# A hybrid decoder layer on eight cores: x given a second time by channels, 1/rms applied behind the products, and the decays' columns beside the stick values'

## The chip, the cores and the metric

The kernel runs on the 8 cores of one Trainium2 chip. Each core computes the output of its own 128 tokens; to do so it computes the recurrences over all 1024 positions of a window that ends with them (what lies ahead of the first token is zero). The cores don't exchange anything. The metric is the device time in microseconds of the slowest core.

## The reference

One pre-norm layer with D = 1024, a SwiGLU block and a last RMSNorm, all in float32. What matters here is its head:

```python
h = rms_norm(x, norm1)                       # x / sqrt(mean(x*x) + 1e-6) * gain, per token
proj = h @ w_in                              # one combined projection
(sb_q, sb_k, sb_v, dn_qkv, dn_z, dn_a, dn_b, hg_q, hg_f, hg_i, hg_g) = split(proj)
sb_o = stick_breaking_attention(...)         # 4 heads x 64
dn_qkv = silu(causal_depthwise_conv(dn_qkv)) # 4 taps, 3 x 512 channels
dn_g = -exp(a_log) * softplus(dn_a + dt_bias); dn_beta = sigmoid(dn_b)
dn_o = gated_delta_rule(...)                 # 4 heads x 128, a triangular solve per 128 tokens
hg_o = hgrn2_recurrence(...)                 # 4 heads, 64 x 64 states
x = x + concat(norms and gates of the three) @ w_out
return rms_norm(x + swiglu(rms_norm(x, norm2)), final_norm)
```

## The kernel before

**Halves and products.** The window is worked through in two halves of 512 tokens (`th` 0 and 1). In each half TensorE computes a list of products, `PRODUCTS`, of the normalised x with pieces of w_in. The kinds are AB (the 8 columns of the decays dn_a and dn_b), K, V and Q (the delta rule's keys, values and queries, 4 pieces of 128 channels each, which go through the short convolution), SK and SV (the sticks' keys and values), F and HI (the HGRN2 gates and inputs), and SBQ, HGQ, Z, G for the core's own tokens. Full precision is reached by splitting both operands in a rounded high part and a low remainder and adding three products (lines 1505 to 1507 by channels with 512 tokens as columns, 1558 to 1560 by tokens with 256 channels as columns).

**Ahead of a product.** Tiles of 128 tokens of x are loaded in order; ScalarE sums the squares and takes the root (`norm_stats`, lines 575 and 576), VectorE inverts it and applies 1/rms and the gain (`norm_scaled`, 999 to 1001), TensorE turns the tile with eight transposes (`norm_turn`, 1476), ScalarE writes the high part (`norm_high`, 589) and VectorE the low one (`norm_low`, 1006). Weights go through a ring of four slots: SyncE's queue loads a slot once the product that used it is done (`ring_load`, 298), ScalarE rounds it (`split_high`, 595), VectorE subtracts (`split_low`, 469; the first four on GpSimd). `splits_after` says which slots are split when a product's result has been taken.

**Behind a product.** ScalarE takes the result out of one of two banks (`take_dense`, 603 to 640). For a K or V piece VectorE then runs the four taps (`convolve`, 1051 for the first and 1053 for the other three), ScalarE takes the sigmoid (`conv_gate`, 696) and GpSimd multiplies (`swish`, 480). From the decays come the running sums (`decay_parts`, `decay_logs`, `decay_rates`, `decay_pe` on TensorE at 1577, `decay_totals`), which go to memory and come back spread over all partitions (`store_decays`, `load_decays`, `apart` at 1062). Each K head then gives a matrix (`key_key`, `scaled_keys`). When all four are there, `substitute` (1098 and 1099) inverts 32 x 32 blocks on VectorE in 31 steps of two operations; the blocks are stored, loaded in another layout (`store_inverses`, `load_inverses`, SyncE's queue) and combined on TensorE (`level_32` at 1605, `level_64`), after which the chunk loop of the delta rule runs in between the next half's products.

**Order.** The order of the work on each engine is written out by hand in the blocks `sync`, `gpsimd`, `scalar`, `vector` and `tensor`; each engine and SyncE's queue work strictly in that order, and semaphores tie them together. `product(e, name, (k, f), ...)` puts f behind the k-th eighth of a product. SyncE's queue has the ring's loads, the decays' and blocks' stores and loads, and the weights of the later stages in one row. After the second half come the output projection and the SwiGLU block in 11 steps (from about 373 us on), whose weights are loaded as their pages come free.

## Time and profile before

| | us |
|---|---|
| median of 2 runs | 504.57 (503.15 and 506.0) |
| the profiled execution | 503.64 |
| its span on the slowest core (core 3) | 501.9 |
| spans of the eight cores | 492.0 to 501.9 |
| TensorE / its weight loads, busy | 448.3 / 383.9 |
| VectorE / ScalarE / GpSimd, busy | 353.0 / 257.5 / 76.6 |

The span runs from the first to the last instruction; 1.7 us lie around it. "Busy" of TensorE counts overlapping matmuls at modelled ends, so that it says that TensorE has work in hand, not that it is at its peak. Three stages stand out in the timelines: the first half up to the inverses (0 to 153 us), the second half with the chunk loop (to about 373 us), and the output projection with the SwiGLU block.

### The profile page before, as it was taken

What the parts mean: (1) busy time and instruction counts of PE and PEld (TensorE: products, weight loads), DVE (VectorE), ACT (ScalarE), POOL (GpSimd) and SP (SyncE); (2) the same over time, 40 slices, a digit from 0 to 9 for tenths busy, and PEclk for the clock granted to TensorE, in tenths of its full rate; (3) what the DMA queues carried; (4) which work ended last, traced back from release to release, by engine and by line L of the source; (5) the groups of instructions that cost most, each with busy time, mean ns of one, the idle gap of its engine ahead of it and who ended that gap; (6) DMA issues with size and microseconds to landing.
All of it is one profiled execution on the core that took longest, in us unless ns stands there. A gap on an engine that the chain in (4) does not pass through costs nothing.

```text
span 501.9 us, 7781 instructions; the slowest of 8 cores (492.0 to 501.9 us)
## 1 busy us (share of the span) xinstructions
PE 448.3 (89%) x3017; PEld 383.9 (76%) x3017; DVE 353.0 (70%) x605; ACT 257.5 (51%) x441; POOL 76.6 (15%) x90
## 2 busy tenths in 40 slices
PE   1898979999956998989998789999998999999994
PEld 1686858798935786867886677998853999999993
DVE  1788686598964565876899967157476788778874
ACT  4688654632643063574532582333443876467553
POOL 7262231050000111211322113023101000000000
PEclk9999988999996999999999999599998888888898
DMA  6822421323135023122613230249979999899301
GB/s 225 298 68 64 153 78 43 101 68 127 42 66 183 19 66 127 42 75 94 161 52 126 78 86 3 84 122 340 361 254 316 323 321 330 295 340 338 140 2 42
DMA packets 26805, 75.95 MB, mean 151 GB/s; under 512 B 13760, under 2 KB 13840, under 8 KB 22032
## 3 DMA queue, kind: packets, MB, share of 16 engines
q1 hardware_dynamic: 26768, 75.45, 46.3%
q8 instruction: 24, 0.39, 0.3%
q14 instruction: 13, 0.11, 0.1%
HBM read 73.33 MB, written 2.11 MB: 150 GB/s over the span
## 4 chain that ended last, share of the span: by engine, by line
PE 56%; DVE 24%; ACT 8%; DMA 5%; issue 5%; SPq 2%; DVEq 0%; ACTq 0%
PE banks L1871 7%; PE banks L1872 7%; PE banks L1873 7%; DVE pages L1099 4%; PE banks L1505 4%; PE banks L1506 4%; PE banks L1507 4%; DVE area L1098 4%; DVE ring_l L469 4%; PE banks L1857 3%; DVE area L1053 2%; DMA pages<-in_x 2%; PE banks L1540 2%; PE banks L1656 2%; DMA pages<-decay_rows 1%
## 5 line engine op out<-in xcount | busy, mean ns | idle before, releaser
L1505 PE MATMUL banks<-act_h,ring_h 128*128 128x512 f32 (+1 forms) x200 | 82.8, 414 | 2.5 <-ACT area L632 2.3
L1506 PE MATMUL banks<-act_l,ring_h 128*128 128x512 f32 (+1 forms) x200 | 78.2, 391 | 0.0
L1507 PE MATMUL banks<-act_h,ring_l 128*128 128x512 f32 (+1 forms) x200 | 78.0, 390 | 0.0
L1505 PEld LDWEIGHTS banks<-act_h,ring_h 128*128 128x128 f32 x200 | 38.9, 194 | 11.8 <-ACT area L632 2.9
L1507 PEld LDWEIGHTS banks<-act_h,ring_l 128*128 128x128 f32 x200 | 38.7, 193 | 8.1
L1506 PEld LDWEIGHTS banks<-act_l,ring_h 128*128 128x128 f32 x200 | 39.0, 195 | 6.1
L1053 DVE SCALAR_TENSOR_TENSOR area<-area 128x512 f32<-128x512 f32 (+1 forms) x60 | 40.6, 677 | 2.1
L469 DVE TENSOR_TENSOR ring_l<-ring_plain,ring_h 128x1024 fp32r<-128x1024 f32 x28 | 34.1, 1221 | 11.4 <-ACT ring_h L595 11.1
L1558 PE MATMUL banks<-ring_h,act_h 128*128 128x256 f32 x128 | 38.7, 302 | 3.4 <-ACT area L640 3.4
L595 ACT ACTIVATE ring_h<-ring_plain 128x1024 fp32r<-128x1024 f32 x32 | 33.6, 1054 | 9.9 <-DMA ring_plain<-in_w_channels 9.9
L1559 PE MATMUL banks<-ring_l,act_h 128*128 128x256 f32 x128 | 37.0, 289 | 0.0
L1560 PE MATMUL banks<-ring_h,act_l 128*128 128x256 f32 x128 | 37.0, 289 | 0.0
L1871 PE MATMUL banks<-pages_rounded 128*128 128x256 f32 x96 | 29.8, 311 | 0.0
L1558 PEld LDWEIGHTS banks<-ring_h,act_h 128*128 128x128 f32 x128 | 25.3, 198 | 5.5 <-ACT area L640 3.8
L1872 PE MATMUL banks<-pages_rounded 128*128 128x256 f32 x96 | 29.3, 306 | 0.0
L1099 DVE TENSOR_TENSOR pages<-pages,area 64x31 f32<-64x31 f32 (+15 forms) x62 | 27.5, 444 | 2.1
L696 ACT ACTIVATE area<-area 128x512 f32<-128x512 f32 (+1 forms) x20 | 11.3, 567 | 29.0 <-DVE area L1053 28.8
L1559 PEld LDWEIGHTS banks<-ring_l,act_h 128*128 128x128 f32 x128 | 25.3, 198 | 0.1
L1560 PEld LDWEIGHTS banks<-ring_h,act_l 128*128 128x128 f32 x128 | 25.3, 197 | 0.0
L480 POOL TENSOR_TENSOR act_plain<-area 128x512 f32<-128x512 f32 (+1 forms) x8 | 7.4, 930 | 112.3 <-ACT area L696 112.3
L1098 DVE TENSOR_TENSOR area<-pages 64x31 f32<-64x31 f32 (+15 forms) x62 | 22.6, 364 | 1.8
L480 POOL TENSOR_TENSOR area<-area 128x512 f32<-128x512 f32 x8 | 11.6, 1452 | 74.2 <-ACT area L696 74.2
(338 smaller groups left out, 1157.3 us busy)
## 6 DMA issues: line engine op xcount, KB each, us to landing
ring_plain<-in_w_channels SPq DMA_DIRECT2D x28, 512.0 KB, 3.7
ring_plain<-in_w_tokens SPq DMA_DIRECT2D x18, 512.0 KB, 4.5
ring_plain<-in_w_down SPq DMA_DIRECT2D x6, 1024.0 KB, 6.7
pages<-in_w_up SPq DMA_DIRECT2D x5, 1024.0 KB, 11.3
act_plain<-in_w_gate SPq DMA_DIRECT2D x5, 1024.0 KB, 9.3
pages<-in_x SPq DMA_DIRECT2D x8, 512.0 KB, 9.1
act_plain<-in_w_out SPq DMA_DIRECT2D x2, 2048.0 KB, 17.2
pages<-in_w_gate SPq DMA_DIRECT2D x3, 1024.0 KB, 8.2
```

Of the source, the lines that this page charges most:

```text
L469: signal(e.tensor_tensor(whole_, ring_plain[:, 1, r % NR], ring_h[:, r % NR].bitcast(F32), ALU.subtract), "first_low" if r < NR else "ring ...
L1053: ins = e.scalar_tensor_tensor(out=dst, in0=raw[:, n % 2, tap:tap + width], scalar=cw[:, tap, ch:ch + 1], in1=dst, op0=ALU.mult, op1=ALU.add)
L1098: settle(e, e.tensor_tensor(tmp, column, row, ALU.mult), "dve_own")
L1099: ins = e.tensor_tensor(below, below, tmp, ALU.subtract)
L1505: e.matmul(to[:, cols], wh[:, k, :], act_h[:, half, k, cols], start=(k == 0), stop=False, skip_group_check=True)
L1506: e.matmul(to[:, cols], wh[:, k, :], act_l[:, half, k, cols], start=False, stop=False, skip_group_check=True)
L1507: mm = e.matmul(to[:, cols], wl[:, k, :], act_h[:, half, k, cols], start=False, stop=(k == KT - 1), skip_group_check=True)
L1558: e.matmul(part, act_h[:, th, k, cols], wh, start=(k == 0), stop=False)
L1559: e.matmul(part, act_h[:, th, k, cols], wl, start=False, stop=False)
L1560: mm = e.matmul(part, act_l[:, th, k, cols], wh, start=False, stop=(k == KT - 1))
L1871: e.matmul(dst, xh, wh, start=start, stop=False, skip_group_check=True)
L1872: e.matmul(dst, xl, wh, start=False, stop=False, skip_group_check=True)
```

## The change

x is passed in a second time, `x_turned`, laid out by channels: [half, 128 channels, 8 groups, 512 tokens]. With it:

- the transposes of x (`norm_turn`) and their copies are gone. In the first half the split operand is x times the gain, without 1/rms (`x_high` on ScalarE, `x_low` on VectorE, 8 pieces of 128x512 each). Squares and roots are still taken from x by tokens. 1/rms is spread over partitions by a product of ones with a diagonal (`spread_rms`) and copied out (`take_rows`), and each K, V, SK and F product of the first half is multiplied by it on VectorE (`scale`); SV and HI, which lie by tokens, get it as ScalarE's scale;
- in the second half x by channels is normalised in place on VectorE (`normalise`, 8 of 128x512) and then split (`y_high`, `y_low`, 4 of 128x1024);
- AB is gone as a product: its 8 columns stand behind the 256 of SV (264 columns a matmul, slots of 1056 elements), with one product for each 128 tokens. SV comes first in both halves: in the first one in four banks at once as x arrives (`first_values`), in the second between HI of the first half and K;
- the first tap of each convolution is on ScalarE (`first_tap`);
- the first two ring slots' low parts are made on VectorE instead of GpSimd, and norm1, the taps, dt_bias and a_log come in one small load.

```diff
 @@ sync @@
-            e.dma_start(xs[0], x_rows[:, 0, :]).then_inc(sem("x_loaded0"), 16)
-            e.dma_start(gain_row, a["norm1"][0].partition_broadcast(P)).then_inc(sem("gain_loaded"), 16)
-            for n in range(1, 4):
+            e.dma_start(small, a["small"]).then_inc(sem("small_loaded"), 16)
+            load_turned(e, 0, 0)
+            ring_load(e, 0)
+            load_turned(e, 0, 1)
+            load_turned(e, 0, 2)
+            ring_load(e, 1)
+            load_turned(e, 0, 3)
+            for n in range(4):
                 load_x(e, n)
...
             ring_load(e, 2)
             ring_load(e, 3)
+            for n in range(4, NT):
+                load_x(e, n)
+            for c in range(4):
+                load_turned(e, 1, c)
...
-                for kind, h, what in (("K", 2, "store decays"), ("K", 3, "load decays"), ("V", 2, "blocks"), ("F", 1, "inverses"), ("HI", 1, "")):
+                for kind, h, what in ((("K", 1, "store decays"), ("K", 2, "load decays"), ("V", 2, "blocks"), ("HI", 1, "inverses")),
+                                      (("K", 2, "store decays"), ("K", 3, "load decays"), ("V", 2, "blocks"), ("F", 1, "inverses"), ("HI", 1, "")))[th]:
 @@ helpers @@
+        def x_high(e, k):
+            signal(e.activation(act_h[:, 0, k, :], xT[0][:, k, :], ACT.Copy, scale=gain_1[:, k:k + 1]), "act_high")
+        def x_low(e, k):
+            signal(e.scalar_tensor_tensor(out=act_l[:, 0, k, :], in0=xT[0][:, k, :], scalar=gain_1[:, k:k + 1], in1=act_h[:, 0, k, :].bitcast(F32), op0=ALU.mult, op1=ALU.subtract), "act_low")
+        def normalise(e, k):
+            signal(e.scalar_tensor_tensor(out=v, in0=v, scalar=gain_1[:, k:k + 1], in1=rstd_rows[1], op0=ALU.mult, op1=ALU.mult), "normalised")
+        def y_low(e, c):
+            signal(e.tensor_tensor(act_l[:, 1, ks, :], xT[1][:, ks, :], act_h[:, 1, ks, :].bitcast(F32), ALU.subtract), "act_low")
+        def scale(e, name):
+            signal(e.tensor_tensor(dst, src, rstd_rows[0], ALU.mult), "scaled")
+        def spread_rms(e, th):
+            signal(e.matmul(bank(6), ones, diagonal, start=True, stop=True), "spread_rms")
 @@ convolve @@
-            settle(e, e.tensor_scalar(dst, raw[:, n % 2, 3:3 + width], cw[:, 3, ch:ch + 1], None, ALU.mult), "dve_own")
 @@ scalar, first half @@
+            split_high(e, 2)
             split_high(e, 3)
+            for i in range(HT):
+                take_dense(e, ("SV", 0, i))
+            unit_splits(e, ("K", 0, 0))
+            decay_logs(e, 0)
+            square(e, HT)
+            tap(e, ("K", 0, 0))
...
+            root_mean(e, 1)
             conv_gate(e, ("K", 0, 1))
 @@ vector, first half, from V 2 on @@
+            scale(e, ("V", 0, 2))
+            lows(e, "V", 0, 2)
+            for k in range(4, 6):
+                normalise(e, k)
             convolve(e, ("V", 0, 2))
             stage_values(e, 0, 1)
+            for k in range(6, 8):
+                normalise(e, k)
+            scale(e, ("V", 0, 3))
+            lows(e, "V", 0, 3)
+            substitute(e, 0, 0, 4)
             convolve(e, ("V", 0, 3))
             stage_values(e, 0, 2)
+            y_low(e, 0)
+            y_low(e, 1)
+            scale(e, ("F", 0, 0))
+            lows(e, "F", 0, 0)
+            substitute(e, 0, 4, 8)
+            y_low(e, 2)
+            y_low(e, 3)
             stage_values(e, 0, 3)
+            scale(e, ("F", 0, 1))
...
 @@ tensor @@
-            for n in range(HT - 1):
-                norm_turn(e, n)
...
-            product(e, ("AB", 0, 0))
-            norm_turn(e, HT)
-            product(e, ("K", 0, 0), (5, lambda: ab_turn(e, 0)))
+            first_values(e)
+            product(e, ("K", 0, 0), (1, lambda: spread_rms(e, 0)))
+            product(e, ("K", 0, 1), (5, lambda: decay_pe(e, 0)))
+            product(e, ("K", 0, 2))
+            product(e, ("K", 0, 3), (1, lambda: spread_rms(e, 1)))
             product(e, ("V", 0, 0), (5, lambda: key_key(e, 0, 0)))
...
-            product(e, ("AB", 1, 0))
+            for i in range(HT):
+                product(e, ("SV", 1, i))
```

## Rows read from the trace of the kernel before

**Rows 1.** The page: busy time by engine, and the chain that ended last by engine.
```profile
PE 448.3 (89%) x3017; PEld 383.9 (76%) x3017; DVE 353.0 (70%) x605; ACT 257.5 (51%) x441; POOL 76.6 (15%) x90
...
PE 56%; DVE 24%; ACT 8%; DMA 5%; issue 5%; SPq 2%; DVEq 0%; ACTq 0%
```

**Rows 2.** Groups by line, 0 to 141 us, VectorE: count | busy us, mean ns | idle before.
```profile
L469 DVE TENSOR_TENSOR ring_l<-ring_plain,ring_h 128x1024 fp32r<-128x1024 f32 x14 | 17.0, 1223 | 1.4 <-ACT ring_h L595 1.3
L1001 DVE SCALAR_TENSOR_TENSOR pages<-pages,area 128x1024 f32<-128x1024 f32 x8 | 14.9, 1861 | 0.3
...
L1006 DVE TENSOR_TENSOR act_l<-banks,act_h 128x1024 fp32r<-128x1024 f32 x8 | 9.8, 1220 | 4.9 <-ACT act_h L589 4.9
...
L1051 DVE TENSOR_SCALAR area<-area 128x512 f32<-128x512 f32 x8 | 3.9, 485 | 4.1 <-ACT area L613 4.1
L1139 DVE TENSOR_TENSOR pages<-banks,area 128x512 f32<-128x512 f32 x4 | 2.7, 685 | 0.0
```

**Rows 3.** Groups by line, 0 to 141 us, TensorE, same columns.
```profile
L1476 PE MATMUL banks<-area,pages 128*128 128x128 f32 x64 | 11.1, 330 | 13.0 <-POOL area L442 10.4 <-DVE pages L1001 2.5
L1527 PE MATMUL banks<-act_h,ab_hl 128*16 128x256 f32 (+1 forms) x24 | 8.0, 350 | 0.0
L1528 PE MATMUL banks<-act_l,ab_hl 128*8 128x256 f32 (+1 forms) x24 | 7.9, 345 | 0.0
```

**Rows 4.** Waits of TensorE, 0 to 150 us: total us, times, longest.
```profile
PE banks L1476 <- POOL area L442: 10.4, 1, 10.4
...
PE banks L1577 <- DVE area L1024: 2.3, 1, 2.3
```

**Rows 5.** Windows: length, busy by engine, granted clock, DMA share, GB/s.
```profile
2.00:15.00 13.00, 3.71 (x16) 3.14 (x16) 3.70 (x5) 6.38 (x13) 8.67 (x24) 1.00 0.84 280
17.50:24.00 6.50, 6.50 (x42) 5.13 (x41) 4.65 (x4) 2.02 (x4) 2.36 (x1) 1.00 1.01 361
147.50:153.00 5.50, 0.05 (x2) 0.05 (x4) 0.00 (x0) 0.00 (x0) 0.00 (x0) 0.83 0.54 88
153.00:159.00 6.00, 5.57 (x73) 4.40 (x73) 2.64 (x3) 3.33 (x6) 0.00 (x0) 0.59 0.69 255
```

**Rows 6.** Timeline of ScalarE: start us, us, what, idle before and its releaser.
```profile
42.77 1.28 ACT L662 ACT_TABLE_LOAD   x1
44.06 0.23 ACT L662 ACTIVATE area<-area 128x32 f32<-128x32 f32 x1
...
155.20 1.06 ACT L595 ACTIVATE ring_h<-ring_plain 128x1024 fp32r<-128x1024 f32 x1 [8.08 <-DMA ring_plain<-in_w_channels]
```

**Rows 7.** Timeline of VectorE, first half.
```profile
36.47 2.33 DVE L1053 SCALAR_TENSOR_TENSOR area<-area 128x512 f32<-128x512 f32 x3
...
55.78 2.33 DVE L1053 SCALAR_TENSOR_TENSOR area<-area 128x512 f32<-128x512 f32 x3
62.13 2.29 DVE L1062 TENSOR_TENSOR pages<-pages,area 128x2048 f32<-128x2048 f32 x1 [4.03 <-DMA pages<-decay_rows]
...
97.09 0.49 DVE L1051 TENSOR_SCALAR area<-area 128x512 f32<-128x512 f32 x1 [2.21 <-ACT area L613]
...
121.33 2.36 DVE L469 TENSOR_TENSOR ring_l<-ring_plain,ring_h 128x1024 fp32r<-128x1024 f32 x2 [1.28 <-ACT ring_h L595]
...
139.95 0.18 DVE L1099 TENSOR_TENSOR pages<-pages,area 64x31 f32<-64x31 f32 x1
```

**Rows 8.** Timeline of the SyncE queue around the end of the first half.
```profile
150.86 0.96 SPq L298 DMA_DIRECT2D ring_plain<-in_w_channels  x2
```

**Rows 9.** Timeline of VectorE, second half.
```profile
261.82 1.23 DVE L469 TENSOR_TENSOR ring_l<-ring_plain,ring_h 128x1024 fp32r<-128x1024 f32 x1
...
284.54 0.18 DVE L1099 TENSOR_TENSOR pages<-pages,area 64x31 f32<-64x31 f32 x1
```

**Rows 10.** Timeline of TensorE: first inverses' product, and after the second substitution.
```profile
152.95 1.28 PE L1605 MATMUL banks<-area,pages 32*32 32x32 f32 x40 [5.46 <-DMA pages<-blocks_tt]
...
287.40 0.42 PE L1558 MATMUL banks<-ring_h,act_h 128*128 128x256 f32 x1 [3.37 <-ACT area L640]
```

More of the change, by code:

```diff
@@ L16 @@
 EPS = 1e-6
+HEADS, TAPS = 4, 4
 NEG = -1e30
@@ L594, in split_high, with first_tap, tap @@
                 e.wait_ge(sem("dense_done"), LAST_USE[r - NR] + 1)
-            signal(e.activation(ring_h[:, r % NR], ring_plain[:, 1, r % NR], ACT.Copy), "ring_high")
+            slot = (slice(None), r % NR, slice(0, RING[r][0].shape[1]))
+            signal(e.activation(ring_h[slot], ring_plain[:, 1][slot], ACT.Copy), "ring_high")
+        def first_tap(e, name, src, width):
+            n = CONV_AT[name]
+            kind, th, h = name
+            wait(e, "swished", n - 1)
+            if kind == "V" or n >= 2 and CONVS[n - 2][0] == "V":
+                wait(e, "v_turned", sum(1 for c in CONVS[:max(n - 1, 0)] if c[0] == "V"))
+            ch = {"Q": 0, "K": DNH, "V": 2 * DNH}[kind] + h
+            return e.activation(cv[:, n % 2, 0:width], src, ACT.Copy, scale=cw[:, 3, ch:ch + 1])
+        def tap(e, name):
+            taken(e, name)
+            signal(first_tap(e, name, raw[:, CONV_AT[name] % 2, 3:], HALF), "tapped")
         def take_dense(e, name):
@@ L1045, in convolve @@
             width = P if kind == "Q" else HALF
-            e.wait_ge(sem("taken"), INDEX[name] + 1)
-            wait(e, "swished", n - 1)
-            if kind == "V" or n >= 2 and CONVS[n - 2][0] == "V":
-                wait(e, "v_turned", sum(1 for c in CONVS[:max(n - 1, 0)] if c[0] == "V"))
+            if th == 0:
+                e.wait_ge(sem("tapped"), n + 1)
+            else:
+                taken(e, name)
             dst = cv[:, n % 2, 0:width]
-            settle(e, e.tensor_scalar(dst, raw[:, n % 2, 3:3 + width], cw[:, 3, ch:ch + 1], None, ALU.mult), "dve_own")
             for tap in range(2, -1, -1):
@@ L1249, in _ @@
-            norm_scaled(e, HT + 2)
+            e.wait_ge(sem("small_loaded"), 16)
+            x_low(e, 0)
+            x_low(e, 1)
+            split_low(e, 0)
+            for k in range(2, 6):
+                x_low(e, k)
+            split_low(e, 1)
+            x_low(e, 6)
+            x_low(e, 7)
+            inverse_root(e, 0)
+            take_rows(e, 0)
+            decay_parts(e, 0)
+            scale(e, ("K", 0, 0))
+            decay_rates(e, 0)
+            lows(e, "K", 0, 0)
             convolve(e, ("K", 0, 0))
-            decay_parts(e, 0)
@@ L1399, in _ @@
             take_scores(e, 1)
-            e.wait_ge(sem("taken"), len(PRODUCTS))
+            e.wait_ge(sem("taken"), takes["taken"])
             e.wait_ge(sem("mix_gains"), 16)
@@ L1547, in product @@
                 ready(r)
-                mm = by_channels(dst, th, r, LAST_TILES if name == ("K", 0, 0) else slice(0, HALF))
+                mm = by_channels(dst, th, r, slice(0, HALF))
+            elif kind == "SV":
+                if i == 0:
+                    e.wait_ge(sem("act_low"), KT + 4)
+                    for r in units:
+                        ready(r)
+                for k in range(KT):
+                    wh, wl = value_columns(k)
+                    xh, xl = (v[:, 1, k, i * P:(i + 1) * P] for v in (act_h, act_l))
+                    e.matmul(dst[:, 0:SBW + NAB], xh, wh, start=(k == 0), stop=False)
+                    e.matmul(dst[:, 0:SBW + NAB], xh, wl, start=False, stop=False)
+                    mm = e.matmul(dst[:, 0:SBW + NAB], xl, wh, start=False, stop=(k == KT - 1))
+                    if k < KT - 1:
+                        after(k)
             else:
@@ L1850, in _ @@
             e.wait_ge(sem("out_w_loaded"), 32)
-            e.wait_ge(sem("taken"), len(PRODUCTS))
+            e.wait_ge(sem("taken"), takes["taken"])
             mix_turn(e, 0)
```

502 lines of the change are left out of this document (249 added, 253 removed).

## The prediction

> **What bounds the kernel now.** I read the page first. TensorE has work in hand for 89% of the span, yet the chain that ended last lies on it for only 56% and on VectorE for 24% [rows 1]: there are stages where VectorE sets the time and TensorE's queue is merely kept filled. So the next view was the waits of TensorE up to 150 us. They are few: 10.4 us for the first transposes and 2.3 us for the decays, in the third eighth of K 2 [rows 4]. Read alone, that says that every column taken from TensorE is time gained. The timelines say otherwise. VectorE's substitution of the first half ends at 140.1 us (139.95 plus 0.18) [rows 7]. Its blocks must go to memory and back before the first combining product, for which TensorE idles 5.5 us and which starts at 152.95 [rows 10]. That is 12.8 us after the substitution, and the chunk loop of the second half hangs on it. TensorE's products between V 3 and there are filling. The second half repeats it: its substitution ends at 284.7 [rows 9], and TensorE, idle 3.4 us, goes on at 287.4 when ScalarE has turned the blocks and then taken F 1 [rows 10]. The two substitutions set the stages; the question is when each ends after the change.
>
> **TensorE's part, gained on paper.** Gone are 64 transposes of 128 columns, the AB products (24 and 24 matmuls up to 141 us) [rows 3], and in exchange SV has 264 columns for 256. Warm transposes start some 0.1 us apart (330 ns is one's length, not the spacing), so the five warm tiles are about 4 us; AB is about 8, since its two groups of 8.0 and 7.9 us overlap; the wider SV costs 3% of 23 us, 0.7. The two products that spread 1/rms are about 0.9 each, estimated from 512 plain float32 columns against 128 in a transpose. Net about 10 us. Moved ahead of K are the first half's SV (11.5 us), ahead of the second half's K the other 11.5. This work has been hidden under the substitutions; I book nothing for it unless TensorE becomes last.
>
> **The front: loads.** Ahead of the ring's fifth load (K 2's weights) SyncE's queue now has 4 turned pieces, 2 slots of 0.54 MB, x's 8 tiles, 2 slots of K 0 and K 1, and 4 turned pieces of the second half: 10.6 MB; with K 2's and K 3's weights 11.6 MB. In the first 15 us the kernel before moves 3.64 MB (13 us at 280 GB/s), then 361 GB/s while loads are packed [rows 5]. So the last of it lands at 15 + 8.0 MB / 361 GB/s = 37 us; at 280 GB/s throughout it would be 43, at 361 throughout 34. ScalarE stands in `unit_splits` of K 0 until then, with the decays' logarithms, the squares of the second half and the first tap of K 0 behind it. The same standstill is in the trace, 8.1 us before ScalarE's copy at 155.2 for weights queued behind the inverses' transfers [rows 6, 8].
>
> **The first half's chain.** After 37.2: the copy 1.0, two table loads of 1.3 with three small functions, so the logarithms are ready near 41.4, the sums' input on VectorE near 41.9 (TensorE has stood in K 1's sixth eighth since about 35), then two subtractions of 1.14 (1223 ns long, started 1.14 apart [rows 2]), and K 0's three taps start at 44.2. Before they start at 36.47 [rows 7]: +7.7 us. The four convolutions keep their spacing (6.0, 6.9 and 6.4 us before, and what is put in their gaps, the scaling and one `normalise`, fits). K 3's would end at 58.1 + 7.7 = 65.8; before, VectorE then waits 4.0 us for the decays until 62.13 [rows 7], a wait that is used up. `apart` starts **3.7 us late**. Up to V 2 VectorE gets scalings of V 0, SK 0, V 1 and SK 1 and two `normalise`, 6 x 0.6 us, where it has two idles of over 4 us now; I book zero, and V 2's product ends at 96.4 + 3.7 = 100.1. If those idles weren't there, up to 3.6 us would be added.
>
> The root of the second half now stands between two sigmoids on ScalarE: two more table loads. A load takes 1.28 us here, and the function behind it starts 1.29 after it [rows 6]; that is 2.6 us, inside K 1's stretch where ScalarE leads, and part of the 7.7's spacing. The Trainium skill, "ScalarE: Activation LUTs" (What ACT_TABLE_LOAD costs), gives about 2.66 us for every switch, drain included: by that the two would be 5.3 and the sum 2.7 us higher; the row decides for 1.28.
>
> From the end of V 2 to the end of the substitution VectorE needs 43.7 us now. Added: scaling of V 2, V 3, F 0 and F 1, 4 x 0.6 (685 ns for a 128x512 operation out of a bank, started 0.6 apart); four `normalise`, 4 x 0.64; four `y_low`, 4 x 1.14; one more ring slot to subtract before the end (7 for 6), 1.14: 10.7 us [rows 2]. Taken away: two first taps, 1.0; the hand-over by ScalarE before V 2's taps, 0.7; idles that fill up, 1.28 [rows 7] and 0.9 of the 4.1 before first taps [rows 2]. Net +6.8: the substitution ends near 150.7, **10.5 us late**. The eight normalising and eight subtracting operations that go (1861 and 1220 ns [rows 2]) lie before 53 us, where VectorE had idle time, so they give back nothing here; their room is taken by `x_low`, four of the `normalise` and the scalings.
>
> **The second half.** The inverses arrive 12.8 us after the substitution as before, and the stage up to V 3 has the same products; AB's filling lay in TensorE's wait. First taps on ScalarE move 0.5 us from one engine to the other in the same chain: zero. Between V 3 and the end of the second substitution VectorE loses two of three ring subtractions (SV has none there any more; one of them at 261.82 [rows 9]) and one tap: -2.8 us. TensorE reaches F 1 earlier but waits for VectorE's stick scan, then as before for ScalarE. What follows is unchanged.
>
> **Sum**: 503.64 + 3.7 + 6.8 - 2.8 = 511.3 us, against the profiled execution, which lies 0.9 below the median of the two runs. I predict 511. Two per cent is 10 us, about what a measurement of this kernel can tell from no change.
>
> **Rivals.**
> - *Columns pass through.* If VectorE's idles take up the added work and TensorE is last, the 10 us of columns are gained, with some of the filling: 492 us. For it: the short list of waits [rows 4]. Against it: the 5.5 us of idle just where the inverses come [rows 10]. It needs the substitution to end by 130. 8%.
> - *Late loads and a slow clock.* At 280 GB/s the ring's sixth load lands at 43 instead of 37, +6, and TensorE's stand in K 1 and again before the inverses grows past 6 us. After the 5.5 us of idle its granted clock is 0.59 for 6 us [rows 5], some 2.5 us lost. Together 503.6 + 7.7 + 6 + 2.5 = 520. It decides as soon as K 3's weights land after 40 us. 25%, as above 514.7. By the Trainium skill, "TensorE: Matmul & The Clock Gate" (What's actually happening), an idle array falls back to 1.2 GHz and a busy one is released to 2.4; the trace agrees at 153 us, and by that rule each new stand costs again.
> - *The front wins.* Loads at 400 GB/s put K 3's weights at 31 us; then `apart` starts on time, and half of the added 6.8 us sinks into idles: 503.6 + 3.4 - 2.8 = 504. 22%.
> - *It doesn't do what it says*, if SV's first products waited for all of x by channels and K still began at 31 us: the late chain stays, so this ends at my forecast, and is held in it.
>
> **Numbers.** Forecast 45% (506 to 515), front wins 22%, late loads 25%, columns 8%. Faster than 494.5: 8%. Slower than 514.7: the late loads and a small part of the forecast's upper end, 27%. Within: 65%. The range 500 to 519 leaves out the columns' rival and the end of the late loads.
>
> **What would show it.** In the new profile: ScalarE idle for a load before the copy for K 2, until 35 to 38 us; TensorE idle 6 us or more before the decays' sums, near 42; K 0's taps at 44; `apart` without a wait, near 66; the last substitution step near 150 and the first combining product 13 us behind; the second substitution's end about 8 us later than 284.7. A first substitution that ends before 142 would make the prediction wrong at `y_low` and `normalise`; a start of K 0's taps before 40, at the loads.

## The result, and the profile after

The changed kernel takes 529.07 us (median of 11 runs) where the kernel before takes 503.57 (10 runs, the two of the front among them): the ratio is 1.0497, with a 95% interval of 1.0465 to 1.0530. It is 5% slower; the prediction was 511 us, with 519 as its upper end. Ratios here and below leave out executions in which one half of the chip ran at a lower clock; of e1 only one was left, so it has none.

The profiled execution's spans are 516.3 to 526.5 us on the eight cores, for 492.0 to 501.9 before. Its page, busy times and chain as in [rows 1]:

```profile
PE 443.0 (84%) x2876; PEld 376.6 (72%) x2876; DVE 352.3 (67%) x604; ACT 265.5 (50%) x451; POOL 76.4 (15%) x88
...
PE 52%; DVE 26%; ACT 9%; DMA 7%; issue 5%; SPq 1%; DVEq 0%; ACTq 0%
```

TensorE has 5 us less in hand, and the span is 25 us longer; the chain lies on TensorE for 52% (56% before) and on VectorE for 26% (24%). The waits of TensorE up to 190 us (us in total, times, longest), to be held against [rows 4]:

```profile
PE banks L1669 <- DVE ring_l L483: 13.2, 1, 13.2
PE banks L1678 <- DVE area L1097: 8.9, 1, 8.9
PE banks L1713 <- DVE area L1183: 8.8, 1, 8.8
PE banks L1691 <- DVE pages L1150: 7.4, 3, 5.9
PE banks L1707 <- DMA pages<-blocks_tt: 3.8, 1, 3.8
```

Three of them are new in size: 8.9 us for the decays' sums (2.3 before), 8.8 for the copy `level_x32` behind the first combining product (1.7 before), 5.9 for the matrix of head 0 (3.3 before).

**The front.** Windows (length, busy time of each engine with its count, granted clock, DMA share, GB/s), as in [rows 5]:

```profile
2.00:15.00 13.00, 1.76 (x8) 1.79 (x9) 4.40 (x6) 5.21 (x9) 8.36 (x24) 1.00 0.96 256
15.00:25.00 10.00, 10.00 (x68) 10.00 (x68) 4.46 (x7) 8.44 (x14) 0.43 (x1) 1.00 1.01 360
25.00:42.00 17.00, 13.38 (x68) 10.77 (x66) 1.81 (x5) 4.09 (x10) 4.33 (x2) 1.00 0.96 301
42.00:50.00 8.00, 2.72 (x9) 2.09 (x10) 3.13 (x6) 7.71 (x13) 0.00 (x0) 0.58 0.02 9
```

Timeline of ScalarE (start us, us, what, idle before and its releaser), and under it VectorE's, to be held against [rows 6, 7]:

```profile
41.18 1.06 ACT L614 ACTIVATE ring_h<-ring_plain 128x1024 fp32r<-128x1024 f32 x1 [12.18 <-DMA ring_plain<-in_w_channels]
42.42 1.06 ACT L614 ACTIVATE ring_h<-ring_plain 128x1024 fp32r<-128x1024 f32 x1 [0.18 <-DMA ring_plain<-in_w_channels]
43.49 1.28 ACT L689 ACT_TABLE_LOAD   x1
...
46.57 0.23 ACT L692 ACTIVATE area<-area 128x32 f32<-128x32 f32 x1
```

```profile
46.83 0.18 DVE L1096 SCALAR_TENSOR_TENSOR area<-area 128x16 f32<-128x16 f32 x1 [11.85 <-ACT area L692]
...
49.49 2.32 DVE L1125 SCALAR_TENSOR_TENSOR area<-area 128x512 f32<-128x512 f32 x3
```

The DMA engines are full to 42 us (share 0.96 and more), at 256, 360 and then 301 GB/s. The weights of K 2 and K 3 are copied at 41.2 and 42.4 us, after ScalarE has stood 12.2 us for them; the decays' logarithms follow, and K 0's three taps start at 49.5 us.

**Behind the first substitution.** SyncE's queue, ScalarE, VectorE, to be held against [rows 8, 10]:

```profile
170.26 0.46 SPq L384 DMA_DIRECT2D area<-in_mix_gain  x1
170.76 6.12 SPq L307 DMA_DIRECT2D ring_plain<-in_w_channels  x3
```

```profile
179.40 1.06 ACT L614 ACTIVATE ring_h<-ring_plain 128x1024 fp32r<-128x1024 f32 x1 [12.27 <-DMA ring_plain<-in_w_channels]
182.18 1.06 ACT L614 ACTIVATE ring_h<-ring_plain 128x1024 fp32r<-128x1024 f32 x1 [1.72 <-DMA ring_plain<-in_w_channels]
```

```profile
180.49 1.22 DVE L483 TENSOR_TENSOR ring_l<-ring_plain,ring_h 128x1024 fp32r<-128x1024 f32 x1 [14.03 <-ACT ring_h L614]
183.27 1.22 DVE L483 TENSOR_TENSOR ring_l<-ring_plain,ring_h 128x1024 fp32r<-128x1024 f32 x1 [1.55 <-ACT ring_h L614]
184.53 1.40 DVE L1183 COPY area<-banks 32x512 f32<-32x512 f32 x2
```

The mixing gains (a row spread over 128 partitions, 0.5 MB) are issued ahead of the ring's weights for K 2 and K 3 of the second half; before, the weights went out at 150.86 [rows 8] and the gains behind them. VectorE stands for these weights with `level_x32` (L1183) behind it in its queue.

**Where the time went.** One core's trace is only a sample: within one execution these starts differ by up to 10 us from core to core (the first combining product of the kernel before, 147.0 to 157.1). So here are the means of the eight cores of each profiled execution, in us. `x32` is the start of `level_x32`.

| | K 0 taps | apart | V 2 taps | substitution ends | first combining product | x32 | 2nd half's x32 |
|---|---|---|---|---|---|---|---|
| before | 36.7 | 62.2 | 96.7 | 139.2 | 151.5 | 157.2 | 302.7 |
| after | 50.4 | 72.8 | 112.4 | 161.6 | 173.2 | 182.0 | 327.7 |
| later by | 13.8 | 10.6 | 15.7 | 22.3 | 21.6 | 24.8 | 25.0 |

Everything that is lost is lost by 182 us. It is lost in three places: 10.6 us up to `apart`, 11.7 from there to the substitution's end, 2.5 behind it. The diff has one thing more that bears on the second of these and that the list of the change leaves out: TensorE's products of the keys for heads 1 and 2 (`key_key`) stood in the third eighth of V 1 and the first of SK 1, and stand now in the seventh of SK 0 and the sixth of V 1. Before a head's product TensorE waits for the matrix of the head ahead.

### The profile page after: what moved, and what is told of

The parts are those of the page before. It is cut to its first block, busy times and chain, and to the rows that moved or that the text cites. A ratio compares the mean times of both kernels' runs of the same rounds, so it can differ in the third digit from the quotient of the medians.

```text
span 526.5 us, 7500 instructions; the slowest of 8 cores (516.3 to 526.5 us)
## 1 busy us (share of the span) xinstructions
PE 443.0 (84%) x2876; PEld 376.6 (72%) x2876; DVE 352.3 (67%) x604; ACT 265.5 (50%) x451; POOL 76.4 (15%) x88
## 4 chain that ended last, share of the span: by engine, by line
PE 52%; DVE 26%; ACT 9%; DMA 7%; issue 5%; SPq 1%; DVEq 0%; ACTq 0%
PE banks L1960 6%; PE banks L1961 6%; PE banks L1962 6%; DMA ring_plain<-in_w_channels 5%; DVE area L1170 4%; DVE ring_l L483 4%; PE banks L1602 3%; PE banks L1604 3%; PE banks L1603 3%; DVE area L1125 3%; PE banks L1946 2%; DVE area L1171 2%; DMA ring_plain<-in_w_sv 2%; DVE pages L1171 2%; PE banks L1620 2%
## 5 line engine op out<-in xcount | busy, mean ns | idle before, releaser
L1602 PE MATMUL banks<-act_h,ring_h 128*128 128x512 f32 x192 | 83.6, 436 | 1.9 <-ACT pages L659 1.9
L1604 PE MATMUL banks<-act_h,ring_l 128*128 128x512 f32 x192 | 78.3, 408 | 0.0
L1603 PE MATMUL banks<-act_l,ring_h 128*128 128x512 f32 x192 | 78.3, 408 | 0.0
L483 DVE TENSOR_TENSOR ring_l<-ring_plain,ring_h 128x1024 fp32r<-128x1024 f32 (+1 forms) x30 | 40.3, 1350 | 23.9 <-ACT ring_h L614 23.8
L1125 DVE SCALAR_TENSOR_TENSOR area<-area 128x512 f32<-128x512 f32 (+1 forms) x60 | 40.6, 677 | 19.4 <-ACT area L624 17.9
L614 ACT ACTIVATE ring_h<-ring_plain 128x1024 fp32r<-128x1024 f32 (+1 forms) x32 | 33.8, 1057 | 30.6 <-DMA ring_plain<-in_w_channels 28.8
L1602 PEld LDWEIGHTS banks<-act_h,ring_h 128*128 128x128 f32 x192 | 38.2, 199 | 12.4 <-issue 3.4
L1603 PEld LDWEIGHTS banks<-act_l,ring_h 128*128 128x128 f32 x192 | 38.2, 199 | 7.3 <-issue 0.5
L1960 PE MATMUL banks<-pages_rounded 128*128 128x256 f32 x96 | 29.6, 309 | 0.0
L1961 PE MATMUL banks<-pages_rounded 128*128 128x256 f32 x96 | 29.0, 302 | 0.0
L1649 PE MATMUL banks<-ring_h,act_h 128*128 128x256 f32 x64 | 20.2, 316 | 5.2 <-ACT area L671 2.0
L1669 PE MATMUL banks<-ring_h,act_h 128*128 128x264 f32 x32 | 10.5, 327 | 13.2 <-DVE ring_l L483 13.2
L1960 PEld LDWEIGHTS banks<-pages_rounded 128*128 128x128 f32 x96 | 20.7, 216 | 0.4 <-issue 0.2
L1961 PEld LDWEIGHTS banks<-pages_rounded 128*128 128x128 f32 x96 | 20.7, 216 | 0.2
L1620 PE MATMUL banks<-ring_plain,area 128*128 128x256 f32 x80 | 20.5, 389 | 0.0
L1962 PE MATMUL banks<-pages_rounded 128*128 128x256 f32 x64 | 19.3, 302 | 0.0
L1650 PE MATMUL banks<-ring_l,act_h 128*128 128x256 f32 x64 | 18.8, 294 | 0.0
```

The costliest lines, as they stand in the source:

```text
L483: signal(e.tensor_tensor(ring_l[slot], ring_plain[:, 1][slot], ring_h[slot].bitcast(F32), ALU.subtract), "first_low" if 2 <= r < NR else " ...
L614: signal(e.activation(ring_h[slot], ring_plain[:, 1][slot], ACT.Copy), "ring_high")
L1125: ins = e.scalar_tensor_tensor(out=dst, in0=raw[:, n % 2, tap:tap + width], scalar=cw[:, tap, ch:ch + 1], in1=dst, op0=ALU.mult, op1=ALU.add)
L1602: e.matmul(to[:, cols], wh[:, k, :], act_h[:, half, k, cols], start=(k == 0), stop=False, skip_group_check=True)
L1603: e.matmul(to[:, cols], wh[:, k, :], act_l[:, half, k, cols], start=False, stop=False, skip_group_check=True)
L1604: mm = e.matmul(to[:, cols], wl[:, k, :], act_h[:, half, k, cols], start=False, stop=(k == KT - 1), skip_group_check=True)
```

## The experiments

They ran in four groups, in which the kernel before takes 496.8 (e1 to e4a), 497.4 (e9, e4, e7, e8), 505.9 (e10, e11, e6) and 497.5 us (e12); each ratio is to the kernel before in the same group. The stage times are held against the first profiles on other chips, and this costs little: e6 is the kernel before up to the substitution's end, and its four times up to there lie within 0.3 us of it; e9 lies within 0.8 us of the first profile of the changed kernel up to there, and 1.4 at x32. The table above, continued (time ratio with its interval):

| | K 0 taps | apart | V 2 taps | subst. ends | combining | x32 | ratio |
|---|---|---|---|---|---|---|---|
| e9 after again | 49.7 | 72.0 | 112.0 | 161.1 | 172.7 | 180.6 | 1.049 (1.045 to 1.052) |
| e1 gains late | 50.1 | 72.5 | 112.6 | 161.8 | 173.8 | 179.8 | none |
| e2 weights first | 43.5 | 65.9 | 105.9 | 155.1 | 166.6 | 174.4 | 1.034 (1.032 to 1.037) |
| e3 both | 42.5 | 65.0 | 104.8 | 154.1 | 166.3 | 172.9 | 1.031 (1.028 to 1.034) |
| e4a early | 50.1 | 72.1 | 110.6 | 157.6 | 169.3 | 177.9 | 1.051 (1.044 to 1.058) |
| e4 all three | 42.9 | 64.9 | 103.1 | 150.1 | 162.0 | 167.8 | 1.021 (1.018 to 1.025) |
| e10 values first | 42.9 | 64.9 | 104.0 | 150.8 | 163.0 | 168.9 | 1.024 (1.018 to 1.031) |
| e7 keys left out | 49.9 | 72.3 | 112.1 | 158.4 | 169.8 | 178.7 | 1.043 (1.041 to 1.046) |
| e11 short AB | 36.0 | 62.7 | 97.6 | 140.2 | 151.6 | 158.1 | 1.002 (0.999 to 1.006) |
| e6 gains first | 36.6 | 61.9 | 96.4 | 138.9 | 151.3 | 159.6 | 1.007 (1.003 to 1.011) |
| e8 first tap | 35.6 | 60.1 | 92.8 | 135.3 | 147.6 | 153.9 | 0.992 (0.989 to 0.994) |
| e12 weights ahead | 35.8 | 60.3 | 92.9 | 135.4 | 147.2 | 148.8 | 0.983 (0.979 to 0.988) |

### The changed kernel again: e9_after_again

> The changed kernel itself once more, beside the others of this group, so that they have it on their own chip. On the chip of the first four experiments the kernel before runs 7 us faster (496.8 for 503.6). If the change's cost lies in the stages up to the inverses, the ratio stays 1.05 (about 521 us where before has 497), and over the eight cores x32 starts 22 to 27 us later than in the profile of before, as on the first chip (182.0 for 157.2, means of eight cores). Rival: part of the 5% belongs to the clock of the first chip (0.91 for 0.94); then the ratio here is 1.04 or less with x32 where it was.

520.5 us where before has 497.4: a ratio of 1.0487, and x32 at 180.6, 23.4 us later than in the profile of before. The loss is in the stages and not in the first chip's clock. This run is what the edits of the changed kernel are read against.

### The front's loads: e2_weights_first

```diff
             for n in range(4, NT):
                 load_x(e, n)
+            ring_load(e, NR)
+            ring_load(e, NR + 1)
             for c in range(4):
                 load_turned(e, 1, c)
-            r = NR
+            r = NR + 2
```

> Two loads moved: the weights of K 2 and K 3 of the first half go ahead of the second half's four turned pieces (2.1 MB) in SyncE's queue. Theory: ScalarE stands for them until 41.2 us and holds the decays' logarithms back; they now land at 32 to 34 us, K 0's three taps start at 40 to 42 us instead of 49.5, and apart starts at 64 to 66 us instead of 71.9 (the decays' way over memory decides again, as before the change); the time falls by 5 to 8 us to about 522. Rival 1: the front's delay doesn't reach the end, as the second half's x is then late for the normalising (it lands near 40 us, first use near 57) or VectorE's queue between apart and V 2 fills the gain up: under 2 us of the time. Rival 2: the volume is the cause wherever it stands in the queue: K 0's taps start at 46 us or later.

`apart` starts at 65.9 for 72.0, and the whole shift goes through to the end: x32 is 6.1 us earlier, the ratio falls from 1.049 to 1.034. So the loads' delay was on the path, and both rivals fall. (The 1.049 is from another group, in which the kernel before takes nearly the same time, 497.4 and 496.8 us.) But K 0's taps start at 43.5, past the 40 to 42 that I gave: on the profiled core the copy still starts only at 35.6 us, in place of 32 to 34:

```profile
35.55 1.06 ACT L616 ACTIVATE ring_h<-ring_plain 128x1024 fp32r<-128x1024 f32 x1 [4.99 <-DMA ring_plain<-in_w_channels]
```

### The gains' place: e1_gains_late, e6_before_gains_first, e3_both

```diff
 e1, the changed kernel
                 if th == 0:
+                    while LAST_USE[r - NR] <= INDEX["SV", 1, HT - 1]:
+                        ring_load(e, r)
+                        r += 1
                     gains(e)
```

> One line of SyncE's queue moved back: the mixing gains (a 4 KB row spread over 128 partitions) are issued behind the ring's loads for K 2 and K 3 of the second half instead of ahead of them. Theory: of the 25.7 us by which the first combining copy x32 is late, 6 came behind the inverses, because in the changed kernel the gains went ahead of these weights (before: behind them); ScalarE's copy of them, 8.6 us after their issue, falls back to about 4.5 us, VectorE's x32 goes from 184.5 to 179 or 180 us, and the time falls by 4 to 6 us, to about 524 (ratio to the kernel before 1.04). Rival: the weights are late because the inverses' small transfers and all eight cores' loads fill the DMA engines, and the gains' half megabyte is about 1.4 us at 360 GB/s: then x32 moves by at most 1.5 us and the time by 0 to 1.5.

From the substitution's end to x32 it takes 18.0 us, as in the kernel before, for 19.4 in e9 and 20.4 in the first profile; x32 comes 0.8 us earlier than in e9. The order is a cause, but of 1.4 to 2.4 us and not of 6. The time can't tell: of e1 one execution is left, 520.1 us, which is 1.047 of the kernel before. My 6 came from the slowest core alone, where the stretch is 23.2 us (18.7 on the slowest core before); it was too much to read from one core.

The opposite edit in the kernel before, where `gains(e)` stands ahead of the loop's entry "HI 1":

> One part of the change alone, in the kernel before: the mixing gains go ahead of the ring's loads behind the inverses in SyncE's queue, as they do in the changed kernel. From the end of the substitution to x32 it is 18.0 us in the kernel before and 20.4 and 19.4 in the changed one on two chips (means of eight cores), and 18.0 in the changed one with the gains behind. Theory: the half megabyte ahead of the two weights costs 1.4 to 2.4 us; x32 comes 19.4 to 20.4 us behind the substitution's end, and the time rises by 1 to 2.5 us (ratio 1.002 to 1.005). Rival: the order is indifferent and the difference between chips made it: 18.0 within 0.5, the time within 0.5 us.

From the substitution's end to x32 it takes 20.6 us for 18.0, and the time rises by 0.7% (interval 0.3 to 1.1%), 3.6 us. The theory had the direction; both sizes are a little above it (19.4 to 20.4 us, 1 to 2.5 us). The rival, that the order is indifferent, falls. With both edits in the changed kernel:

> Both edits together, the gains behind the ring's loads and the weights of K 2 and K 3 ahead of the second half's turned pieces. Theory: they lie one behind the other on one chain, so they add: 9 to 14 us off, 515 to 520 us (ratio to before 1.023 to 1.033); the rest, some 14 us, is the work added on VectorE between V 2 and the substitution's end and the shift of apart. Rival: if the whole is bound by TensorE's columns and clock, the sum is smaller than either part's sum by more than 3 us.

x32 is 7.7 us earlier than in e9, where the two parts alone give 6.1 and 0.8, and the ratio is 1.031 for 1.049, which is 9 us: the low end of the theory. The sum isn't smaller than its parts, so the rival falls.

### Work moved ahead of V 2: e4a_early, e4_all

```diff
 scalar
                 take_dense(e, ("SV", 0, i))
+            for n in range(HT, NT):
+                square(e, n)
+            root_mean(e, 1)
             unit_splits(e, ("K", 0, 0))
...
 (in words) vector: inverse_root 1 behind decay_parts, take_rows 1 behind the scaling of K 1,
 normalise 0 to 6 between there and V 0's taps, 7 behind them, y_low 0 and 1 ahead of V 2's scaling;
 scalar: y_high 0 to 2 ahead of V 2's tap
...
 tensor
-            product(e, ("K", 0, 1), (5, lambda: decay_pe(e, 0)))
+            product(e, ("K", 0, 1), (2, lambda: spread_rms(e, 1)), (5, lambda: decay_pe(e, 0)))
```

> Loads as in the changed kernel; only the place of work is moved: ScalarE squares the second half's x and takes its root while it would stand for the weights of K 2 and K 3, the spreading product goes from K 3 to K 1, and of the normalising and subtracting of the second half's x all but two subtractions (1.14 us each) stand ahead of V 2's product, in VectorE's idles (2.3, 3.4, 2.5 and 1.6 us between 77 and 109 us) and ahead of apart. Theory: four normalising operations (2.6 us) and two subtractions (2.3) leave the stretch from V 2's end to the substitution's end, which goes from 52.3 to about 47.5 us, and two table loads (2.6 us) leave K 1's stretch; against it four of them now lie ahead of apart without a wait to hide them, about 1.3 us; together 4 to 6 us off, about 524. Rival: the idles aren't free, as ScalarE and TensorE follow VectorE there; V 2's product then ends 3 to 5 us later and the time moves by less than 2 us.

The mean over the eight cores has the substitution's end 3.5 us and x32 2.6 us earlier than in e9, and V 2's taps too, by 1.4 us: the idles took the work. But the time shows nothing of it (ratio 1.051, interval 1.044 to 1.058). By the trace it is half a success, by the time inconclusive. With e2's and e1's edits:

> Three edits together: weights of K 2 and K 3 ahead of the second half's turned pieces, the gains behind the ring's loads, and the second half's squares, root, normalising and most of its subtracting moved ahead of V 2. Against the changed kernel the first two moved x32 by 9.1 us (mean of eight cores), the third alone by 4.1. Theory: they lie on one chain and add up, x32 at 168 to 170 us, the time 506 to 508 where before has 497 (ratio 1.018 to 1.023); what is left is work on VectorE that the change adds and that no idle takes: eight scalings of 0.6 us and two subtractions. Rival: with the loads early there is less idle for the moved work to fill; then x32 is at 171 to 173 and the ratio stays near 1.03.

506.2 us and x32 at 167.8: the theory, with 506 to 508. Together the edits take 12.8 us off x32, for 10.3 of e3 and e4a taken singly. The changed kernel is then still 2.1% slower than the kernel before; by the table it is 2.7 us late at `apart`, 3.7 more at V 2's taps and 4.5 more at the substitution's end. What of this is the added work on VectorE and what the later end of the loads no run separates.

### The order of the values: e10_values_first

```diff
             convolve(e, ("K", 0, 3))
+            scale(e, ("V", 0, 0))
             normalise(e, 3)
-            normalise(e, 4)
             apart(e, 0)
-            scale(e, ("V", 0, 0))
...
+            convolve(e, ("V", 0, 0))
             scaled_keys(e, 0, 0)
-            convolve(e, ("V", 0, 0))
```

> On top of the three edits together, the order of the value stretch is as in the kernel before: V 0 is scaled ahead of apart, its first tap is ahead of the exponentials of the spans on ScalarE, and V 0, V 1 and V 2 get their taps ahead of the ring's subtraction. Why: as means of eight cores V 0's taps start 10.8 us behind apart in the changed kernel (10.5 with the three edits) and 5.1 in the kernel before, where ScalarE took V 0 while VectorE waited for the decays; from apart to V 2's taps it is 39.9 (38.2) for 34.5. Theory: this is the part of apart to V 2 that the prediction booked at zero; V 0's taps come 3 to 6 us behind apart, V 2's taps at 99.5 to 101.5 instead of 103.1, the substitution ends 2 to 3 us earlier than 150.1, the time falls to 503 to 504.5 (ratio 1.012 to 1.017). Rival: TensorE, which stands 7 us for head 0's matrix there, sets the stretch, and the matrix needs the same exponentials; then V 1's product starts as late as now and the time moves by less than 1 us.

A miss. V 0's taps do start 4.6 us behind `apart` in place of 10.5, and V 1's 3.2 us earlier, but V 2's are 1.0 later than in e4 and nothing comes off. Neither account fits: the rival had V 1 unmoved. V 0's place isn't what sets V 2's product. The traces say more. In every one of these kernels V 2's taps start 5.4 to 6.7 us behind the matrix of head 3, and the four matrices (`scaled_keys`) form a chain, as TensorE begins a head's product only when the matrix ahead is done. Their starts behind `apart`, in us, means of eight cores:

| | head 0 | head 1 | head 2 | head 3 | V 2's taps |
|---|---|---|---|---|---|
| before | 9.9 | 15.6 | 23.0 | 28.6 | 34.5 |
| after | 9.3 | 18.0 | 27.0 | 32.9 | 39.6 |
| e4 | 9.4 | 18.6 | 26.9 | 32.8 | 38.2 |
| e10 | 7.4 | 14.7 | 26.0 | 33.4 | 39.1 |

In e10 the matrices of heads 0 and 1 come 2 and 4 us earlier than in e4, that of head 2 only 0.9, and that of head 3 0.6 later: a ring's subtraction now lies between V 1's taps and head 2's matrix, and VectorE waits 1.1 us more there for ScalarE's squares of the keys. TensorE's waits for the matrices come to 10.0 us in this stretch in e4 and to 9.5 in e10. That is a reading of traces; no run moves the matrices alone.

### The two engines' shared port: e7_keys_left_out

```diff
-            v = kd[th].rearrange("p j h c -> p (j h) c")
+            w = P if th else 4
+            v = kd[th].rearrange("p j h c -> p (j h) c")[:, :, 0:w]
```

> Left out: GpSimd's scaling of the first half's keys, cut to 4 of 128 columns (2048 elements a partition to 64). In the profile it runs for 4.6 us from 126.8, and beside it VectorE's subtraction of a ring slot takes 4.03 us for 1.2, and the two subtractions of x take 3.45 for 2.36. Theory: the two engines take turns at a port of memory, so that VectorE loses what GpSimd takes; without it the substitution ends 3 to 4 us earlier (from 161.6 to about 158, mean of eight cores), and the time falls by 3 to 4. Rival: VectorE's long operation is a wait for ScalarE's copy that the profile counts as work; then the end doesn't move by more than 1 us.

GpSimd and VectorE in the changed kernel, and the scaling and the subtraction in this one (the timelines of both engines, each on its profiled core):

```profile
126.84 4.59 POOL L501 TENSOR_TENSOR pages<-pages,area 128x2048 f32<-128x2048 f32 x1
...
127.88 0.68 DVE L1084 TENSOR_TENSOR area<-banks,area 128x512 f32<-128x512 f32 x1
128.48 4.03 DVE L483 TENSOR_TENSOR ring_l<-ring_plain,ring_h 128x1024 fp32r<-128x1024 f32 x1
```

```profile
127.67 1.28 POOL L502 TENSOR_TENSOR pages<-pages,area 128x64 f32<-128x64 f32 x1
...
129.31 1.21 DVE L483 TENSOR_TENSOR ring_l<-ring_plain,ring_h 128x1024 fp32r<-128x1024 f32 x1
```

VectorE's subtraction takes 1.21 us once GpSimd's scaling is short. In the changed kernel it ends at 132.51, that is 1.1 us behind GpSimd's end at 131.43: by these times it stood still from its start until then, and did its work after. The operation ahead of it, which has one input in a bank, took 0.68 us in the middle of GpSimd's, and 0.68 at 109.07 with GpSimd idle. The substitution ends 2.7 us earlier than in e9 and the ratio falls by 0.5%, 2.6 us (its executions take 517.1 to 518.1 us, for 519.5 to 520.8 in e9): the theory, at a little less than its size. The Trainium skill, "SBUF — State Buffer" (SBUF: two separate sides), says that the pair of ports that VectorE and GpSimd share is locked for a whole instruction and the other engine is blocked; the trace agrees for the subtraction. The kernel before stands in the same way, so most of this is no cost of the change:

```profile
107.65 3.61 POOL L487 TENSOR_TENSOR pages<-pages,area 128x2048 f32<-128x2048 f32 x1
...
107.76 3.56 DVE L1099 TENSOR_TENSOR pages<-pages,area 64x31 f32<-64x31 f32 x1
```

### The columns: e11_before_short_ab

```diff
-                    for k in range(KT):
+                    for k in (0, KT - 1):
                         e.matmul(dst[0:2 * NAB, cols], ab_hl[:, k, :], ...)
```

> Left out, in the kernel before: three quarters of the AB products (two of the eight groups of channels, so 12 matmuls in place of 48 in all; the decays are then not those of the reference). It prices the columns that the change takes off TensorE. Theory: TensorE's 8 us for AB up to 141 us lie beside work on VectorE and ScalarE that sets the time; in the first half K 0 can start some 3 us earlier, but its taps wait for ScalarE and x; the time falls by 0 to 2 us, ratio 0.996 to 1.0. Rival: columns pass through, and six of eight parts of AB (about 6 us) come off the time: ratio 0.988 or less.

Nothing comes off: 1.002, interval 0.999 to 1.006, and x32 is where it was within 0.9 us. The rival would have needed 0.988. The columns of AB are filling.

### One part alone: e8_before_first_tap

```diff
+                e.activation(raw[:, n % 2, 3:], src, ACT.Copy)
+                ins = first_tap(e, name, src, HALF)
...
-            settle(e, e.tensor_scalar(dst, raw[:, n % 2, 3:3 + width], cw[:, 3, ch:ch + 1], None, ALU.mult), "dve_own")
```

> One part of the change alone, in the kernel before: the first tap of every convolution on ScalarE (0.7 us behind the copy of the product), in place of VectorE (0.5 us). Theory: VectorE sets both stages, but the tap moves inside the same chain from one engine to the next, so a convolution neither gains nor loses more than 0.2 us; only where VectorE has a backlog (V 3, K 1 to K 3 of the second half) 0.5 us each are gained: 0 to 2 us off, ratio 0.996 to 1.0. Rival: ScalarE leads in the K stages, the 0.7 us are added to it four times in each half, and the time rises by 2 to 4 us, ratio 1.004 to 1.008.

492.2 us for 497.4, ratio 0.992: better than the theory allowed. Against the profile of before, V 2's taps start 3.9 us earlier and the substitution ends 4.0 us earlier. The gain is all in the first half (from x32 to the second half's x32 it is 145.5 us in the kernel before and 145.8 here), and it comes in small pieces: 1.0 at K 0, 1.1 more up to `apart`, 1.8 from there to V 2. It lies ahead of V 2's taps, where I had booked nothing; behind V 2, in the backlog where I had the gain, nothing was gained (42.5 us to the substitution's end in both). That VectorE is what the next convolution waits for in the K and V stretches fits this; the run changes ScalarE's work with it and doesn't show it by itself. e12, with the same edit on another chip, has these four times again within 0.2 us.

### A version that beats both: e12_weights_ahead

```diff
-  for kind, h, what in (... ("V", 2, "blocks"), ("F", 1, "inverses"), ("HI", 1, "")):
+  for kind, h, what in (... ("V", 2, "blocks"), ("F" if th else "HI", 1, "inverses"), ("HI", 1, "")):
```

> On top of the kernel before with its first taps on ScalarE: one entry of SyncE's order moved, so that the ring's weights for K 2 and K 3 of the second half, whose slots come free with the last HI product near 138 us, are issued ahead of the first half's inverses instead of behind them (150.9 in the profile of before). Why: with the gains ahead of these two loads x32 came 2.6 us later and the time rose by 0.7%, so their place is on the path. In the kernel before x32 starts 5.7 us behind the first combining product (157.2 and 151.5, means of eight cores), because VectorE first subtracts those weights; the product itself is done 2 us behind its start. Theory: the subtraction is done before the inverses are back, x32 comes some 2 to 2.5 us behind the first combining product, 3 us earlier, and with the first taps the ratio to before is 0.983 to 0.987. Rival: a megabyte of loads ahead of the inverses' many small rows delays these by as much; the combining product then starts 3 us or more later behind the substitution (12.3 in the kernel before) and the ratio stays at 0.99 or above.

SyncE's queue and VectorE in this kernel:

```profile
133.56 0.80 SPq L298 DMA_DIRECT2D ring_plain<-in_w_channels  x2
137.10 0.47 SPq L330 DMA_DIRECT2D blocks_t<-pages  x1
...
146.62 0.48 SPq L370 DMA_DIRECT2D area<-in_mix_gain  x1
```

```profile
145.03 2.36 DVE L469 TENSOR_TENSOR ring_l<-ring_plain,ring_h 128x1024 fp32r<-128x1024 f32 x2 [1.65 <-ACT ring_h L595]
150.51 1.40 DVE L1120 COPY area<-banks 32x512 f32<-32x512 f32 x2 [3.11 <-PE banks L1615]
```

The weights go out 3.5 us ahead of the inverses, and are subtracted 3 us before `level_x32` has anything to copy. x32 comes 1.5 us behind the first combining product, for 5.7, and 5.2 us earlier than in e8. The inverses aren't slowed (11.9 us from the substitution's end to the combining product, 12.3 before). 488.4 us where before has 497.5: ratio 0.983 (interval 0.979 to 0.988), as the theory had it, with more gained at x32 than its 3 us; this kernel is 1.7% faster than the kernel before and 6% faster than the changed one.

## Why the prediction was wrong

The forecast had the kernel slower, as it is, and the chain that it followed was the right one. Three terms were too small (the loads, the stretch up to V 2, what the second half gives back), and one step was held "as before" that wasn't. By its own steps:

- **The front: loads.** This is the step that failed first. The volume was right (11.6 MB), the rate wasn't: I took 361 GB/s, the best window of the kernel before, for all that follows 15 us; it held to 25 us (360), but after that it was 301, and before 15 us 256 instead of 280. The last copy came at 42.4 us instead of 37.2, and `apart` 10.6 us late by the means instead of 3.7. My own text gave 43 us for 280 GB/s throughout. Both rates were in [rows 5], and I chose the upper one for all that was left; their middle, 320, would have given 40. e2 shows that this is on the path: 6.1 us of x32, 1.4% of the time.
- **The first half's chain.** From the last copy to K 0's taps I had 7.0 us (37.2 to 44.2) and it was 7.1 (42.4 to 49.5), so this step held; with the late loads K 0's taps came 13.8 us late for my 7.7. The 4.0 us of wait ahead of `apart` were used up as said, 3.2 of them by the mean: 10.6 late for 3.7.
- **Up to V 2: booked zero.** By the means `apart` to V 2's taps took 39.6 us for 34.5, +5.1. I had named the bound ("up to 3.6 us would be added") and taken the end that speaks for the change. By the matrices of the table in e10 the 5.1 are -0.5 up to head 0, +2.9 between heads 0 and 1, +1.6 to head 2, +0.3 to head 3 and +0.8 from there to V 2's taps. Of the 2.9, 1.3 are one small operation of VectorE for head 1, which takes 1.44 to 1.46 us for 0.17 on all eight cores beside a fill with zeros on GpSimd:

```profile
88.31 1.81 POOL L574 MEMSET pages<- 128x2048 f32 x1
...
88.70 1.45 DVE L1142 TENSOR_SCALAR area<-area 128x4 f32<-128x4 f32 x1 [3.37 <-ACT banks L718]
```

The kernel before has such stands too (0.9 us on all cores for head 0's, up to 1.3 for head 2's). TensorE stands for the matrices 6.7 us in this stretch for 3.3 before, in the places of `key_key` that the change moved and that the sum doesn't have. e4a and e10 move 1.4 us and -1.0 of the 5.1; how much the new places, the scalings and the later hand-over to ScalarE cost each stays open.

- **V 2 to the end of the substitution.** The term was right in size: +6.6 us by the means of V 2's taps to the end (49.2 for 42.5) for my +6.8. But that is in part luck, as its parts weren't: e4a takes two `y_low` and four `normalise` out, 4.8 us of my terms, and the stretch only falls to 47.0, so that more than half of these cost nothing there; and on the profiled core VectorE stands beside GpSimd for about 5.3 us (3.45 for 2.36, 4.03 for 1.21, 1.24 for 0.18 and 1.53 for 1.21), for 3.9 before (3.56 and 0.69, each for 0.18), which I hadn't in the sum.
- **"The inverses arrive 12.8 us after the substitution as before".** For the inverses that was right (11.6 by the means, 12.3 before). But I followed the chain only to the first combining product, not to `level_x32` behind it in VectorE's queue, and not SyncE's queue, where the gains overtook two of the ring's loads. That is the missing 2.5 us at x32, of which e1 gives back 1.4 to 2.4; e6 and e12 show the same from two other sides. The diff shows it: half 0's order ends with "HI 1, inverses", and the extra entry that let the ring's loads out ahead of the gains is gone.
- **Between V 3 and the second substitution: -2.8.** It was -0.6 (38.5 us for 39.1 from V 3's taps to the end). The two subtractions are gone as said, but on the profiled core VectorE now waits 1.5 us for ScalarE's copy within the substitution.
- **Table loads.** The row's price held: 43.49, and the next function 1.30 us behind it (44.79).

The sum by what was measured: +10.6, +5.1, +6.6, +2.5, +0.2 from x32 to the second half's x32, together 25.0 us; 503.6 and that is 528.6, and the profiled execution took 528.2. These are shifts between marks and add up by construction; what the sum shows is that nothing is lost behind the last of them.

**The rivals.** "Late loads and a slow clock", 25%, with 520 us, came nearest: its condition (K 3's weights after 40 us) was met, and TensorE's clock fell to 0.58 at 42 to 50 us and 0.70 at 175 to 200. By the Trainium skill, "TensorE: Matmul & The Clock Gate" (What's actually happening), an idle array falls back to the lower clock; the trace agrees in both windows. What these windows cost by themselves no run here separates. This rival carried the loads and not the other terms, and so it too ended 9 us short. "Columns pass through" is refuted for AB's columns by e11, and by the result for the whole. "The front wins" needed K 3's weights at 31 us. Each booking of zero or "as before" had been made in the change's favour: with the other end of each of my own bounds (6 for the loads, 3.6 up to V 2, the 2.8 of the second half) the same sum is 523.7.

## What to carry to other kernels

Lay a moved load into the one row of its queue and follow every engine that stands behind it to the next thing that the chain needs: some 2 us of this change's loss (1.4 to 2.5) and the 5.2 that e12 gains at x32 lay in the order of SyncE's queue and not in any engine's work. A product's columns are worth nothing while another engine's chain sets the stage, but half a microsecond taken from VectorE in each convolution of the first half came to 4 us by V 2. And read a stretch over all eight cores before pricing it: the slowest core's trace gave 6 us for what was 1.4 to 2.4.

## What the runs showed of the hardware

- Loads that are packed for 40 us on all eight cores ran at 214 to 266 GB/s a core (2 to 15 us), 345 to 367 (15 to 25) and 295 to 318 (25 to 42), at a busy share of the DMA engines of 0.91 to 1.02; a full share isn't one rate.
- The ring's loads behind the inverses' small rows take 4.8 us from issue to ScalarE's first copy in the kernel before (mean of eight cores), and 6.7 in the same kernel with the gains' 0.5 MB ahead of them (e6); in the changed kernel 6.8, and 5.6 with the gains behind (e1). Ahead of the small rows (e12) they cost the inverses nothing (11.9 us from the substitution's end to the first combining product, for 12.3).
- A VectorE operation can stand for as long as GpSimd's beside it runs: 4.03 us for 1.21, 3.56 for 0.18, and 1.45 for 0.17 beside a fill. Not each does: one with an input in a bank took its 0.68 us in the middle of GpSimd's 4.59.
